# Attention outputs kept with features on partitions, and an output projection taken unit by unit

## The chip, the cores and the metric

The kernel runs on one core of a Trainium2 chip, in one launch. The metric is the device time of the launch in microseconds; the median of three runs is given. Engines are named TensorE (PE; its weight loads PEld), VectorE (DVE), ScalarE (ACT), GpSimd (POOL) and SyncE (SP), which issues most DMAs. All data is float32.

## The reference

Two layers, 512 tokens of 1024 features. Each layer mixes tokens in four head groups of 4 heads by 64 channels, normalizes each group's 256 channels by their root mean square, projects with w_out, adds to x, and then applies a mixture of 32 experts (top 2).

```python
for l in range(DEPTH):
    h = rms_norm(x, attn_norm[l])
    x = x + mixer(h, ...)                 # below
    h = rms_norm(x, ffn_norm[l])
    x = x + hier_moe(h, ...)              # router, 2 of 32 experts, silu(t@w_gate)*(t@w_up) @ w_down

# mixer
proj = h @ w_in                           # 1024 -> 2668
o_a = stick_breaking_attention(...)       # group A
o_b = banded_attention(... window 128, sinks)          # group B
o_c = nsa_attention(...)                  # group C: gate0*o_cmp + gate1*o_slc + gate2*o_win
o_d = mla_attention(...)                  # group D
o = jnp.stack([o_a, o_b, o_c, o_d], axis=2)            # 4 groups of 256
o = rms_norm(o, out_norm.reshape(4, 256)).reshape(B, S, 1024)
return o @ w_out
```

## The kernel before, in words

Tokens come in four tiles t of 128. x stays in SBUF as (token, tile, feature). The kernel has an instruction list per engine, written by hand, and counting semaphores between them (`after(ins, name)` counts up, `wait_ge(..., at(name, n))` waits). No scheduler moves anything: the order is that of the Python loops.

**Attention.** After the projection by w_in and the norms of q and k, 46 *rounds* run in a software pipeline `for U in range(-2, NRD + 3)`, one loop per engine. A round is one tile of queries i for a *pair* of heads p of a kind: 8 rounds of A (stick breaking), 8 of B, 2 of cmp, 8 of slc, 8 that alternate win (pair 0) and lat (which transposes group D's q and k), 4 of win (pair 1), 8 of D. TensorE does in iteration U `scores(U+2)`, `turn(U)` (transposes of probabilities), `turn_back` of a pair that ended with round U-2, and `values(U-1)`. VectorE does `logits(U+2)` or `stick(U+1)`, then `head_out(U-2)`. ScalarE does the copies out of PSUM and the exponentials. PSUM banks: 0 to 3 scores, 4 and 5 turned probabilities, 6 the values of a pair with features on partitions (two heads of 64) and 512 tokens in the row, 7 for turning them back.

**A pair's output.** When a pair's four rounds are done, ScalarE copies bank 6 to oT, TensorE transposes it in four pieces of 128x128 into bank 7 (`turn_back`, L731), and VectorE (`head_out`, L1287 to L1307) computes f = gate / denominator for each token and head in a few ops of 8 columns and multiplies bank 7 by it into xoc, with tokens on partitions. Groups A to C are squared and summed by ScalarE during later rounds (`sum_group`).

**The end of attention.** After the last round ScalarE sums group D's squares, VectorE makes the mean, GpSimd the power -0.5 (L1506), VectorE the product. GpSimd has meanwhile done the same for groups A to C together (L1552, L1555, a product of 4x768 columns). TensorE waits for both (`og_rdy`, `o_rdy`), transposes all of xoc back in 32 pieces (L558), copied out with the gain g_out by ScalarE and VectorE. Then the projection: 8 halves of 512 columns, each 8 matmuls over k (L780), added to x by VectorE (L1359); between them a finished tile of x is transposed for the experts (L577) and its router logits made (L774).

**Weights.** SyncE's queue loads w_out (4 MB, into ring slots 2 and 3) when all of kind win are done, in one DMA, and behind it experts 0 and 1. Expert 4 follows after the last `turn_back`, experts 2 and 3 after the last projection matmul, expert 5 after the normalized x is written out, expert 6 and on as slots come free. Small parameters of a layer (`params`, 23 DMAs) are loaded at the start, and for layer 1 in layer 0 between routing and expert 6. A matmul of float32 shows as two instructions in the trace, a transpose as one.

## Time and profile before

| | us |
|---|---|
| median of 3 runs | 1405.04 (1404.22 to 1405.08) |
| the profiled execution | 1404.35 |
| its span, first to last instruction | 1402.4 |
| TensorE busy | 1182.6 (84%) |
| VectorE busy | 442.1 (32%) |
| ScalarE busy | 315.5 (22%) |
| GpSimd busy | 244.3 (17%) |
| TensorE on the chain that ended last | 64% |
| DMA on that chain | 18% |

The chain of waits goes back from the last instruction, at each step to what released it. The span is two layers of some 700 us: projection by w_in, attention, output projection, routing, experts. In the first layer attention lies at about 207 to 330 us and the output projection at 348 to 410. The experts are TensorE's at first and wait for the weights of w_up in their second half (15% of the chain).

### The profile page before, as it was taken

To read this page: it belongs to the slowest core of one execution; us is meant where nothing else is said; L and a number is where in the kernel's file an instruction comes from. 1 tells how busy PE (TensorE), PEld (TensorE's weight loads), DVE (VectorE), ACT (ScalarE), POOL (GpSimd) and SP (SyncE) were. 2 spreads that over 40 slices of the span, in tenths; PEclk is the share of its full clock that TensorE was granted. 3 is DMA by queue.
4 is the path that set the end of the run, shared out by engine and by line. 5 is a ranking of instruction groups with operands and counts; after the bars stand their busy time and mean duration, and the time that the engine had idled before them with its cause. 6 is when DMAs were issued, how large, how long until landed. Compare 5 with 4: busy or idle time off the path is not lost.

```text
span 1402.4 us, 17522 instructions
## 1 busy us (share of the span) xinstructions
PE 1182.6 (84%) x6878; PEld 702.4 (50%) x6878; DVE 442.1 (32%) x1019; ACT 315.5 (22%) x923; POOL 244.3 (17%) x219
## 2 busy tenths in 40 slices
PE   4999998796985998788879999788969589987783
PEld 2555565464454554444445566455645455544441
DVE  1111228664124221111230211677531422211123
ACT  2111136574120000000020111466811200000000
POOL 0110000702001222221110110043010033222210
PEclk9999999898996999999979999989989689999997
DMA  6321400018037999999752151000540769999995
GB/s 206 113 90 45 103 1 1 1 36 355 15 134 236 374 379 394 392 386 387 309 205 90 54 124 15 0 1 1 216 174 31 299 245 387 387 385 392 391 375 197
DMA packets 84319, 278.12 MB, mean 198 GB/s; under 512 B 20095, under 2 KB 42623, under 8 KB 66572
## 3 DMA queue, kind: packets, MB, share of 16 engines
q1 hardware_dynamic: 71628, 251.21, 48.2%
q0 software_dynamic: 11456, 21.58, 4.7%
q10 hardware_dynamic: 1152, 4.19, 0.7%
q8 instruction: 56, 0.92, 0.3%
q14 instruction: 27, 0.22, 0.0%
HBM read 271.12 MB, written 23.11 MB: 210 GB/s over the span
## 4 chain that ended last, share of the span: by engine, by line
PE 64%; DMA 18%; DVE 6%; SPq 6%; issue 3%; ACT 2%; POOL 1%; POOLq 0%; DVEq 0%; ACTq 0%
PE ps L586 21%; DMA arena<-in_moe_w_up 15%; PE ps L818 10%; PE ps L780 8%; SPq L465 5%; PE ps L688 4%; PE ps L830 3%; PE ps L721 3%; PE ps L706 3%; PE ps L810 3%; PE ps L558 2%; DMA arena<-expert_out 1%; DVE arena L1275 1%; PE ps L774 1%; SPq L454 1%
## 5 line engine op out<-in xcount | busy, mean ns | idle before, releaser
L818 PE MATMUL ps<-arena,hT 128*64 128x256 f32 x2048 | 270.1, 397 | 57.5 <-DMA arena<-in_moe_w_up 55.7
L586 PE MATMUL ps<-arena,hT 128*128 128x384 f32 (+1 forms) x896 | 295.7, 491 | 4.9 <-ACT hT L889 4.6
L586 PEld LDWEIGHTS ps<-arena,hT 128*128 128x128 f32 x896 | 171.8, 193 | 120.3 <-issue 10.7
L818 PEld LDWEIGHTS ps<-arena,hT 128*64 128x64 f32 x2048 | 136.3, 140 | 164.3 <-DMA arena<-in_moe_w_up 86.2
L889 ACT ACTIVATE sq<-ps 128x128 f32<-128x128 f32 x128 | 35.6, 278 | 503.1 <-PE ps L824 279.2
L1566 POOL DMA_INDIRECT expert_out<-sq,to_row x64 | 65.0, 1016 | 362.2 <-DVE sq L1467 320.2
L1456 DVE TENSOR_TENSOR hT<-ps,g_ffn 128x512 f32<-128x512 f32 x66 | 45.6, 692 | 258.5 <-PE ps L810 258.5
L830 PE MATMUL ps<-arena,sq 128*64 128x512 f32 x512 | 120.8, 592 | 0.9 <-ACT sq L889 0.9
L780 PE MATMUL ps<-arena,hT 128*128 128x512 f32 x256 | 112.3, 594 | 1.8 <-ACT hT L889 1.8
L889 ACT ACTIVATE arena<-ps 128x512 f32<-128x512 f32 (+4 forms) x234 | 92.8, 446 | 78.0 <-PE ps L706 20.8
L1506 POOL TENSOR_TENSOR rs<-ss,neghalf 128x8 f32<-128x8 f32 (+4 forms) x14 | 36.9, 2637 | 338.7 <-DVE ss L1110 338.7
L688 PE MATMUL ps<-arena 64*128 64x256 f32 (+7 forms) x320 | 74.0, 485 | 10.3 <-DVE hT L1244 6.7
L780 PEld LDWEIGHTS ps<-arena,hT 128*128 128x128 f32 x256 | 47.7, 190 | 57.6 <-issue 55.5
L706 PE MATMUL ps<-con,hT 128*128 128x128 f32 x376 | 62.7, 294 | 13.8 <-DVE hT L1276 12.4
L889 ACT ACTIVATE hT<-hT,mrow 128x256 f32<-128x256 f32 (+3 forms) x128 | 67.9, 536 | 11.6 <-DVE mrow L1264 11.4
L1467 DVE COPY sq<-ps 128x512 f32<-128x512 f32 x64 | 44.2, 691 | 77.0 <-PE ps L830 77.0
L706 PEld LDWEIGHTS ps<-con,hT 128*128 128x128 f32 x376 | 42.7, 146 | 46.2 <-DVE hT L1276 22.0
L810 PE MATMUL ps<-con,hT 64*128 64x64 f32 x400 | 54.8, 280 | 9.9 <-DMA hT<-expert_in,of_token 9.9
L810 PEld LDWEIGHTS ps<-con,hT 64*128 64x128 f32 x400 | 47.8, 200 | 30.1 <-issue 19.9
L1561 POOL DMA_INDIRECT hT<-expert_in,of_token x50 | 48.2, 965 | 73.5 <-DVE of_token L1441 47.4
L830 PEld LDWEIGHTS ps<-arena,sq 128*64 128x64 f32 x512 | 36.8, 137 | 46.6 <-issue 37.7
L889 ACT ACTIVATE arena<-ps,rsx 128x384 f32<-128x384 f32 (+3 forms) x40 | 17.8, 481 | 183.5 <-PE ps L586 183.5
(213 smaller groups left out, 1097.2 us busy)
## 6 DMA issues: line engine op xcount, KB each, us to landing
arena<-in_moe_w_gate SPq DMA_DIRECT2D x64, 1024.0 KB, 21.8
arena<-in_moe_w_up SPq DMA_DIRECT2D x64, 1024.0 KB, 26.2
arena<-in_moe_w_down SPq DMA_DIRECT2D x64, 1024.0 KB, 25.4
arena<-in_w_in SPq DMA_DIRECT2D x12, 1536.0 KB, 7.3
arena<-in_w_out SPq DMA_DIRECT2D x2, 4096.0 KB, 13.3
arena<-expert_out SPq DMA_DIRECT2D x8, 1024.0 KB, 8.1
arena<-in_nsa_cmp_w SPq DMA_DIRECT2D x4, 1024.0 KB, 14.8
expert_in<-arena ACTq DMA_DIRECT2D x8, 512.0 KB, 2.9
```

What stands on the lines that cost most here:

```text
L465: sp.dma_start(dst, src).then_inc(s_[s], 16)
L586: ins = mm(ps[:, t, 0:n], hTc[:, k, t * P:(t + 1) * P], win[c % 2][:, k, 0:n], start=k == 0, stop=k == KC - 1)
L688: after(mm(ps[:, banks[side], 0:n], q_of(kind, p, i, side), k_of(kind, p, i, n, side), start=True, stop=True), "scores")
L706: ins = nc.tensor.transpose(ps[:, 4 + side, c0:c0 + P], prb[(2 * U + side) % 4][:, c0:c0 + P], ident)
L780: ins = mm(ps[:, j % 3, :], hTc[:, k, j // 2 * P:(j // 2 + 1) * P], w_o[:, k, j % 2 * 512:(j % 2 + 1) * 512], start=k == 0, stop=k == KC - 1)
L810: ins = nc.tensor.transpose(ps[:, 4 + s % 2, k * S:(k + 1) * S], xe[s % 4][:, k::KC], con[0:S, C_ID:C_ID + S])
L818: ins = mm(ps[c * S:(c + 1) * S, 2 + s % 2, 0:FH].rearrange("p (g f) -> p g f", g=2), xeT[s % 2][:, k, :], ring_gu[s % NRING][:, :, k, c * ...
L830: ins = mm(ps[hf * S:(hf + 1) * S, (0, 6)[s % 2], :], aT[:, s % 2, c, :], ring_d[s % NRING][:, c, hf * 512:(hf + 1) * 512], start=c == 0, ...
L889: return nc.scalar.activation(out_, in_, f, **kw)
L1456: return V.tensor_tensor(xeT[s], ps[:, 4 + s, :].rearrange("p (k s) -> p k s", k=KC), bc(g_ffn[:, :].unsqueeze(2), [P, KC, S]), ALU.mult)
L1561: pool.indirect_dma_start(xe[e % 4], None, xn_rows, bass.IndirectOffsetOnAxis(ap=of_token[0:S, e:e + 1], axis=0), bounds_check=T - 1, oob_ ...
L1566: pool.indirect_dma_start(y_rows, bass.IndirectOffsetOnAxis(ap=to_row[:, e:e + 1], axis=0), ye[e % 4], None, bounds_check=4 * T - 1, oob_i ...
```

## The change

Outputs of attention stay with features on partitions, in `oc` (chunk k of 8: two heads; 512 tokens). Group A's pairs are copied there with the gain by ScalarE. For the others VectorE computes the factor f in `factors`, an iteration earlier; TensorE spreads it (`spread`): eight matmuls whose stationary operand is one column of f broadcast to 64 columns and whose moving operand is the identity, so that bank 7 holds f of a token in all 64 rows of a head. VectorE multiplies oT by bank 7 (`apply`). Squares are taken by ScalarE of whole chunks, and summed over features by TensorE (`group_sums`, eight matmuls with a single column of ones). GpSimd multiplies chunks 2 to 7 by the gain and takes the power -0.5 group by group. The norm's factor is a number per token and group, so it goes behind the projection: the projection is cut into 32 units (tile, half, group) of two matmuls, and VectorE adds each to x times that factor. Units of groups A to C of tiles 0 and 1 stand first; the first two ahead of the last values. w_out is loaded in eight DMAs of 64 partitions, in the order of heads; out_norm in four small ones, turned with the position table. The normalized x goes through two buffers.

Diff, cut to its core:

```diff
-                load(w_o, a["w_out"][bass.ds(l, 1)].rearrange("o (p k) n -> p (o k) n", k=KC), "wout_in")
+                for g in range(4):
+                    for side, r in enumerate(HALVES):
+                        load(w_o[r, 2 * g:2 * g + 2, :], by_chunk(a["w_out"][bass.ds(l, 1)], g, side), "wout_in")
...
-                (g_out[:, :], of("out_norm").rearrange("o (p k) -> p (o k)", k=KC)),
+                *[(cpos[CMP_L + 2 * g:CMP_L + 2 * g + 2, :].rearrange("p (s c) -> p s c", s=2),
+                   of("out_norm").rearrange("o (g p s c) -> g (o p) s c" if g in (0, 3) else "o (g s p c) -> g (o p) s c", g=4, p=2, s=2)[g])
+                  for g in range(4)],
...
+        SUMS_AT = {R_GRP_A + 3: 0, R_GRP_B + 5: 1, R_GRP_C + 4: 2}
+        units = [(t, h, g) for t in (0, 1) for g in range(3) for h in range(2)] + [(0, h, 3) for h in range(2)]
+        units += [(2, h, g) for g in range(3) for h in range(2)] + [(1, h, 3) for h in range(2)]
+        units += [(3, 0, 0), (3, 1, 0), (3, 0, 1)] + [(2, h, 3) for h in range(2)]
+        units += [(3, 1, 1), (3, 0, 2), (3, 1, 2)] + [(3, h, 3) for h in range(2)]
...
-                def turn_back(pp):
-                    pe.wait_ge(s_["oT_rdy"], at("oT_rdy", pp + 1))
-                    for t in range(NT):
-                        ins = nc.tensor.transpose(ps[:, 7, t * P:(t + 1) * P], oT[pp % 2][:, t * P:(t + 1) * P], ident)
+                def spread(U):
+                    q = out_no(U)
+                    pe.wait_ge(s_["fac_rdy"], at("fac_rdy", q + 1))
+                    if q:
+                        pe.wait_ge(s_["head_out"], at("head_out", q))
+                    for t in range(NT):
+                        for side in range(2):
+                            c = 2 * t + side
+                            ins = mm(ps[HALVES[side], 7, t * P:(t + 1) * P], den2[:, c:c + 1].broadcast_to([P, HD]), ident, start=True, stop=True)
+                def group_sums(g):
+                    pe.wait_ge(s_["osq_rdy"], at("osq_rdy", 2 * g + 2))
+                    for t in range(NT):
+                        for p in range(2):
+                            ins = mm(ps[:, 7, t:t + 1], osq[p][:, t * P:(t + 1) * P], ones[:, 0:1], start=p == 0, stop=p == 1)
+                def unit(n):
+                    t, h, g = units[n]
+                    if n == 0:
+                        pe.wait_ge(s_["wout_in"], at("wout_in", 128))
+                    if n >= 3:
+                        pe.wait_ge(s_["wo_ev"], at("wo_ev", n - 2))
+                    for p in range(2):
+                        ins = mm(ps[:, n % 3, :], oc[:, 2 * g + p, t * P:(t + 1) * P], w_o[:, 2 * g + p, h * 512:(h + 1) * 512], start=p == 0, stop=p == 1)
...
+                    if U == NRD:
+                        unit(0)
+                        unit(1)
+                    if 0 <= U - 2 and scaled_out(U - 2):
+                        spread(U - 2)
                     if has_values(U - 1):
                         values(U - 1)
...
-                    transposes([xoc[:, t, k::KC] for t in range(NT)], P, G_O[k % 2] + k // 2, k % 2, step=k // 2)
+                for n in range(2, NU):
+                    unit(n)
+                    if n == 6:
+                        group_sums(3)
+                    if n + 1 in TURN_AFTER:
+                        t = TURN_AFTER[n + 1]
+                        pe.wait_ge(s_["wo_ev"], at("wo_ev", unit_done(t)))
+                        turn_tile(t, G_H)
...
-                    after(V.tensor_tensor(xs, xs, ps[:, j % 3, :], ALU.add), "wo_ev")
+                    after(V.scalar_tensor_tensor(xs, ps[:, n % 3, :], rs[:, 32 + 4 * t + g:33 + 4 * t + g], xs, ALU.mult, ALU.add), "wo_ev")
...
-                og = xo[:, :].rearrange("p (t g c) -> p t g c", t=NT, g=4)[:, :, 0:3, :]
-                after(G.tensor_tensor(og, og, by_group(rs).unsqueeze(3).broadcast_to([P, NT, 3, 256]), ALU.mult), "og_rdy")
+                for g in range(1, 4):
+                    gain_of(2 * g)
+                    gain_of(2 * g + 1)
+                    root_of_group(g)
```

TensorE's queue at the end of attention, before. L688 are scores, L706 turned probabilities, L721 values, L731 `turn_back`, L558 the 32 transposes, L780 the projection, L577 a tile's turn:

```order
L731 MATMUL ps<-con,arena 128x128 x4
L721 MATMUL ps<-arena,sq 64x128 x2
L706 MATMUL ps<-con,hT 128x128 x6
L721 MATMUL ps<-arena,sq 64x128 x4
L706 MATMUL ps<-con,hT 128x128 x8
L721 MATMUL ps<-arena,sq 64x128 x14
L731 MATMUL ps<-con,arena 128x128 x4
L558 MATMUL ps<-con,arena 128x128 x32
L780 MATMUL ps<-arena,hT 128x512 x24
L577 MATMUL ps<-con,x 128x128 x8
```

The same place after the change. L743 are turned probabilities, L758 values, L772 `spread`, L784 `group_sums`, L799 the units, L614 a tile's turn:

```order
L772 MATMUL ps<-con,den 64x128 x8
L758 MATMUL ps<-arena,sq 64x128 x2
L743 MATMUL ps<-con,hT 128x128 x6
L758 MATMUL ps<-arena,sq 64x128 x4
L743 MATMUL ps<-con,hT 128x128 x8
L758 MATMUL ps<-arena,sq 64x128 x6
L799 MATMUL ps<-arena 128x512 x4
L758 MATMUL ps<-arena,sq 64x128 x8
L772 MATMUL ps<-con,den 64x128 x8
L799 MATMUL ps<-arena 128x512 x10
L784 MATMUL ps<-ones,sq 128x1 x8
L799 MATMUL ps<-arena 128x512 x18
```

The 32 transposes are gone; two units stand ahead of the last values, and 14 matmuls of units and group D's sums stand where TensorE waited.

GpSimd's queue behind the rope products (L1538 to L1547), before:

```order
L1546 TENSOR_TENSOR arena<-arena 128x4x4x16
L1547 TENSOR_TENSOR arena<-arena 128x4x4x16
L1552 TENSOR_TENSOR rs<-ss,neghalf 128x4x3
L1555 TENSOR_TENSOR arena<-arena,rs 128x4x768
L1506 TENSOR_TENSOR rs<-ss,neghalf 128x4
```

The same place after, where cposT holds the gains (L1604):

```order
L1624 TENSOR_TENSOR arena<-arena 128x4x4x16
L1625 TENSOR_TENSOR arena<-arena 128x4x4x16
L1604 TENSOR_SCALAR arena<-arena,cposT 128x512 x2
L1576 TENSOR_TENSOR rs<-ss,neghalf 128x4
L1604 TENSOR_SCALAR arena<-arena,cposT 128x512 x2
L1576 TENSOR_TENSOR rs<-ss,neghalf 128x4
L1604 TENSOR_SCALAR arena<-arena,cposT 128x512 x2
L1576 TENSOR_TENSOR rs<-ss,neghalf 128x4
```

One product of 4x768 columns became six of 512, two for each of groups B, C and D, each pair followed by the group's power.

## Rows read from the trace of the kernel before

**Rows 1.** Windows; columns: stretch, length, busy PE PEld DVE ACT POOL, PEclk, DMA, GB/s.

```profile
222.00:249.00 27.00, 25.24 (x226) 16.62 (x226) 22.54 (x63) 20.37 (x69) 2.80 (x1) 0.92 0.01 2
249.00:272.00 23.00, 15.32 (x88) 9.00 (x86) 17.93 (x38) 10.91 (x36) 22.37 (x16) 0.75 0.00 1
272.00:300.00 28.00, 27.61 (x250) 19.64 (x246) 17.74 (x59) 20.17 (x66) 1.30 (x2) 0.96 0.00 1
300.00:330.00 30.00, 29.32 (x236) 20.03 (x232) 15.07 (x54) 24.47 (x79) 1.88 (x1) 1.00 0.59 242
```

**Rows 2.** Windows at the end of attention, same columns.

```profile
320.00:330.00 10.00, 9.40 (x87) 6.48 (x85) 3.76 (x12) 7.83 (x26) 1.88 (x1) 1.00 0.97 408
330.00:340.00 10.00, 0.69 (x6) 0.42 (x4) 5.54 (x5) 2.30 (x9) 6.74 (x3) 0.79 1.02 421
340.00:350.00 10.00, 7.85 (x37) 6.76 (x38) 4.16 (x5) 2.75 (x4) 0.00 (x0) 0.70 0.55 224
```

**Rows 3.** Chain of waits from 300 to 345: start us, us, what.

```profile
328.12 2.29 POOL rs L1552
...
330.48 5.33 POOL arena L1555
335.81 5.45 issue
```

**Rows 4.** Timeline: start, us, engine line op out<-in xcount [idle before <-releaser].

```profile
328.13 1.90 PE L721 MATMUL ps<-arena,sq 128*64 128x128 f32 x28
...
331.42 4.40 DVE L1297 TENSOR_SCALAR den<-den 128x8 f32<-128x8 f32 x1 [3.38 <-PE ps L731]
...
338.88 1.02 POOL L1506 TENSOR_TENSOR rs<-ss,neghalf 128x4 f32<-128x4 f32 x1 [3.08 <-DVE ss L1110]
...
341.26 6.00 PE L558 MATMUL ps<-con,arena 128*128 128x128 f32 x32 [9.87 <-issue]
```

**Rows 5.** Chain of waits, output projection; last row timeline, an eviction.

```profile
348.15 20.84 PE ps L780 x48
...
402.68 6.87 PE ps L780 x16
409.55 1.71 PE ps L774 x16
...
409.59 0.69 DVE L1359 TENSOR_TENSOR x<-x,ps 128x512 f32<-128x512 f32 x1 [6.40 <-PE ps L780]
```

**Rows 6.** Chain of waits from 262 to 300.

```profile
265.46 4.32 issue
...
278.28 1.03 PE ps L721 x16
...
280.95 0.44 PE ps L731 x4
```

**Rows 7.** Timeline, GpSimd and VectorE side by side.

```profile
265.52 3.42 POOL L1539 TENSOR_TENSOR arena<-arena,g_qk 128x1536 f32<-128x1536 f32 x1
265.74 3.22 DVE L1301 TENSOR_TENSOR den<-den,gates 128x8 f32<-128x8 f32 x1
```

**Rows 8.** Timeline; page's DMA issues (KB, us to landing); windows around nsa_cmp_w1.

```profile
311.51 0.33 SPq L465 DMA_DIRECT2D arena<-in_w_out  x1
...
arena<-in_w_out SPq DMA_DIRECT2D x2, 4096.0 KB, 13.3
...
arena<-in_nsa_cmp_w SPq DMA_DIRECT2D x4, 1024.0 KB, 14.8
...
830.00:832.00 2.00, 2.00 (x7) 1.14 (x6) 0.91 (x2) 0.00 (x0) 1.57 (x1) 1.00 1.05 396
836.00:838.00 2.00, 2.00 (x8) 1.21 (x7) 0.00 (x0) 0.00 (x0) 0.00 (x0) 1.00 1.17 175
```

**Rows 9.** Timeline, issue of g_out for layer 1; chain of waits at the start.

```profile
436.44 0.43 SPq L454 DMA_DIRECT2D g_out<-in_out_norm  x1
...
21.85 3.27 DMA w_rt<-in_moe_w_expert
```

More of the change, by code:

```diff
@@ L295, in params, with by_chunk @@
             ]
+        def by_chunk(rows, g, side):
+            order = "o (g p s c) n -> s g c (o p) n" if g in (0, 3) else "o (g s p c) n -> s g c (o p) n"
+            return rows.rearrange(order, g=4, p=2, s=2, c=HD)[side, g]
         def late_params(l):
@@ L332, in build @@
         G_LAT = (11, 9)
[L333 to L334 removed]
+        G_H = (13, 12)
         def group_of(j):
```

254 lines of the change are left out of this document (134 added, 120 removed).

## The prediction

> **What bounds the kernel now.** I read the granted clock and busy shares by stretch first, then the chain of waits, then single instructions around the end of attention, then the DMAs. The profiled execution took 1404.35 us (span 1402.4), 0.7 us under the median of 1405.04. Times below are of the first layer's end of attention; the second layer repeats it 686 us later.
>
> - From 272 to 330 us TensorE is busy 27.6 of 28 and 29.3 of 30 us [rows 1]: the rounds of branches C and D are TensorE's, and an instruction added there costs its full time. From 249 to 272 us it is busy 15.3 of 23 us: VectorE and GpSimd set the pace there.
> - From 330 to 340 us it is busy 0.7 us [rows 2]. The chain steps [rows 3]: a `pow` on GpSimd (2.3), the product of three groups by their factor on GpSimd (5.3), then 5.45 us that the view calls issue. The instructions explain those [rows 4]: VectorE's 8-column op stood from 331.4 for 4.40 us, to the end of the GpSimd product; then came group D's squares, its mean, `pow`, product, and 32 transposes from 341.26, on a granted clock of 0.70 in that stretch.
> - The output projection starts at 348.15 and its last unit ends at 409.55 [rows 5], 61.4 us: 128 instructions of 128x512 (16 take 6.87 us, so 54.96 us), route logits of tiles 0 and 1 (2 x 1.71) and three turns of a tile (the rest, 3.0 us).
> - What follows (routing, experts) starts from that last unit: the ring slots 2 and 3 are loaded after it. An earlier end moves all of it.
>
> **What is taken from the end of attention.** Before, TensorE finishes the values of the last round but one at about 328.9 (12 of the 28 instructions that begin at 328.13 [rows 4]); from there to 409.55 are 80.6 us. Now the queue holds from that point: two units of the projection, the last values, the spread matmuls of the last pair, the remaining 30 units with the turns and logits, and group D's sums. Summed from rows:
> - the projection with turns and logits, as before: 61.4 (64 matmuls in both);
> - the last values, 16 instructions of 64 columns: 1.03 [rows 6];
> - one spread, 8 matmuls on halves of a bank, the same shape as those values: 1.03;
> - group D's sums, 8 matmuls with a full 128-column load and one moving column. No row has one moving column; the nearest are the route logits, 16 instructions in 1.71 us [rows 5], which are set by the load. I take 1.71, between 0 and 1.71.
>
> Together 65.2 us, so the last unit ends at 394.1: **15.5 us less per layer**. The 32 transposes, the big GpSimd product and the drop of the clock go. Group D's own chain (copy, product, square, gain, sums, `pow`) is behind 12 units, 20.6 us; its parts are 0.7 us each on VectorE and ScalarE and about 1 us on GpSimd, at most 7, so nothing is late there. An eviction takes 0.69 [rows 5] and there are now 32 of them instead of 8; a unit keeps TensorE for 1.72, so VectorE follows, cost nothing. If that cover failed, each unit would cost the difference.
>
> **What is added ahead of it.** In the rounds, 12 turns of 4 transposes (0.44 each [rows 6]) become 10 spreads (1.03), and three group sums (1.71) appear. By stretch, without the last pair:
> - up to 249 us: minus two turns of group A (0.88), plus one spread in place of a turn (0.59), plus one sum (1.71): +1.4.
> - 249 to 272 us: three spreads. TensorE waits 4.32 us there before a turn [rows 6], while VectorE's 8-column product takes 3.22 us beside a GpSimd product of 3.42 [rows 7]. GpSimd's own queue sets that moment, so two of the three spreads disappear in the wait and one stands behind it: +0.5 (between 0 and 1.8).
> - 272 to 330 us: five spreads in place of turns (2.95) and two sums (3.42), 6.4. TensorE has 1.1 us idle there [rows 1]. I take +5.8 (5.3 to 6.4).
>
> Sum **+7.7 per layer**, between 6.7 and 9.6. ScalarE does 8 squares of 512 columns in place of 16 of 256 with their accumulator reads, beside TensorE: nothing. GpSimd gets six products of 128x512 by a gain; at the price of its product of 3072 columns (5.33) one is 0.9 us [rows 3]. They collide with VectorE's small ops at most once each: nothing taken, up to 5.3 per layer kept for the range.
>
> **The load of w_out.** It is issued at 311.51 [rows 8], and the first unit of the projection now stands 17.4 us behind that; with the spreads and the sum that are added in between (0.59 + 0.59 + 1.71) 20.3 us. Until now it had 36.6, to 348.15. One load to 128 partitions landed in 13.3 us; now there are eight, each to 64 partitions. The nearest row is nsa_cmp_w1, two loads to 64 partitions: while they run the DMAs move 175 GB/s, where a load to 128 partitions moves 396 [rows 8]. The same rate makes 4.19 MB/175 = 24.0 us, plus the 2.7 that 13.3 holds over 4.19 MB/396, so 26.7, a stall of 6.4 us; at the rate of the old load there is no stall. The w1 loads are in runs of 512 bytes, these in 4 KB, so I stay below the row: 23.3 us, **a stall of 3 us per layer**, range 0 to 6.4. Units 0 and 1 stand ahead of the last values, so the stall moves everything behind them. The expert loads queued behind it were through by 350 [rows 2] and may end 10 us later, since nothing asks for them before the last unit.
>
> The Trainium skill (SBUF — State Buffer, "Door 1: The DMA port swizzle") says that partitions 0 to 63 reach only 8 of 16 ports, and that transfers to two disjoint halves serialize; it speaks against splitting this load. By its asymptote of 218 GB/s and 2 us fixed the load would take an estimated 21.2 us and the stall be 0.9; by its 196 GB/s measured at 1 MiB 23.4 and 3.1. The trace's 175 agrees in kind and is lower.
>
> **Parameters.** g_out's one DMA becomes four small ones. SP is busy 0.43 us with such an issue [rows 9] and the start of the program waits for the last parameter (21.85 us in the chain [rows 9]): three more are +1.35 us. The same list is issued again ahead of expert 6 of layer 0, from where the weight stream runs to the end of the layer: +1.35. Together **+2.7**.
>
> **Sum.** 2 x (15.5 - 7.7 - 3.0) - 2.7 = 6.9 us faster: 1404.35 - 6.9 = 1397.5 profiled, 1398 for the median.
>
> **Rivals.**
> 1. *The load is no stall and the additions are partly covered.* Halves follow each other in one queue and the old load's rate holds; the added TensorE work is at its lower bound. 2 x (15.5 - 6.7) - 2.7 = 14.9, or 1390; with the sums at half their price 1385. For it: 4 KB runs, VectorE's wait before round 30 is shortened. Against: TensorE's 98%.
> 2. *Half-partition load, full price.* Stall 6.4: 2 x (15.5 - 7.7 - 6.4) - 2.7 = 0: 1405, no change. For it: 175 GB/s on the same partitions. Against: the runs are eight times longer.
> 3. *The factor chain on VectorE becomes the wait* (slower). A spread needs VectorE's small SBUF-only ops to be done, where the old turn needed only ScalarE's copy; and GpSimd now has six gain products in those rounds and at the end, each of which can hold such an op, as the 3.22 and 4.40 us show [rows 4, 7]. Price 6 x 0.9 = 5.3 per layer: 2 x (15.5 - 7.7 - 3 - 5.3) - 2.7 = -3.7, or 1409. It decides from 3.5 us per layer on. For it: TensorE has no slack in those rounds. Against: the factors are computed a round early, and only the gains of B and C fall in the rounds.
> 4. *The tail isn't covered.* Group D's factor arrives only after unit 12 and TensorE waits. With 7 us of chain against 20.6 that needs a hidden order on GpSimd; each us late is one us per layer; at 5 us 1408.
>
> **How the numbers follow.** Forecast 0.45 (1393 to 1402), rival 1 0.22, rival 2 0.15, rival 3 0.12, rival 4 0.06. A measurement of this kernel can tell 0.2% (2.8 us) from no change. Faster: forecast and rival 1, 0.67; within: most of rival 2 and edges, 0.14; slower: rivals 3 and 4 and the worst of 2, 0.19. Range: rival 1's lower part at 1386, rival 3 at 1409.
>
> **What would show it.** The first unit of the projection at about 341 (328.9 + 7.7 + 1.35 + 3.0) at granted clock 1.0, with what released it (a DMA means the stall); the last unit of layer 0 ending near 406.1 (409.55 - 4.8 + 1.35); spreads at 1.03 and sums at 1.71 per eight matmuls; no TensorE gap over 1 us between units 2 and 31; load of w_out landing in 21 to 27 us; first projection matmuls of the layer 1.35 later. Wrong if TensorE stands before spreads for fac_rdy, if the sums cost far less than 1.71, or if the load stalls over 6 us.

## The result

The changed kernel takes 1413.74 us, the median of 4 runs (1412.72 to 1414.90); the kernel before took 1405.06 in the same comparison. The ratio is 1.0061, with a 95% interval of 1.0043 to 1.0079: it is slower by 0.6%, some 8.7 us. The forecast of 1398 and its range, 1386 to 1409, were wrong, and so was the sign.

One run of e5 below took 2241 us and one of the kernel before 1797, in a slower state of the chip; no comparison uses them.

The profiled execution took 1413.51 us (before 1404.35), its span 1411.7. The busy times of the kernel after, from its page:

```profile
span 1411.7 us, 18282 instructions
...
PE 1210.3 (86%) x7166; PEld 719.9 (51%) x7166; DVE 462.6 (33%) x1057; ACT 306.5 (22%) x867; POOL 253.7 (18%) x233
```

TensorE is busy 27.7 us more than before, although the 64 transposes at the end of attention are gone and the projection has as many matmuls as before. That time went into the rounds: into sums and spreads, and into matmuls that ran at the lower clock. The windows of rows 1, now of the kernel after (stretch, length, busy PE PEld DVE ACT POOL, PEclk, DMA, GB/s):

```profile
222.00:249.00 27.00, 24.46 (x179) 15.71 (x179) 18.76 (x51) 18.21 (x54) 1.02 (x1) 0.82 0.00 1
249.00:272.00 23.00, 16.20 (x140) 10.73 (x138) 16.58 (x36) 10.54 (x34) 20.72 (x11) 0.81 0.01 1
272.00:300.00 28.00, 25.51 (x216) 17.74 (x218) 14.91 (x49) 15.09 (x48) 9.94 (x10) 0.88 0.00 1
300.00:330.00 30.00, 28.75 (x260) 20.12 (x256) 18.79 (x61) 19.71 (x62) 1.57 (x1) 1.00 0.11 25
```

Two numbers stand out against [rows 1]: TensorE issues 179 matmuls in the first stretch where it had issued 226, and its granted clock is 0.82 there and 0.88 from 272 to 300, where it had been 0.92 and 0.96.

**The end of attention did what was forecast.** The chain of waits of the kernel after, from the first unit (L799) to the last; L758 are the last values, L784 group D's sums, L614 a tile's turn, L839 the route logits:

```profile
349.33 3.86 PE ps L799 x8
353.19 1.02 PE ps L758 x16
354.21 0.87 PE ps L772 x16
355.08 8.84 PE ps L799 x20
363.93 1.68 PE ps L784 x16
365.61 15.56 PE ps L799 x36
...
409.70 5.15 PE ps L799 x12
```

There is no piece of waiting between 349.33 and the end of the last unit at 414.85. That is 65.5 us where [rows 3, 5] had 80.6, so 15.1 us less per layer (forecast 15.5).

**The rounds lost more than that.** The first unit starts at 349.33. The same point was at 328.9 before, and attention itself starts 0.6 us later (208.34 after 207.75): 19.8 us were added in front of it, where I had summed 7.7 and a stall of 3. With 2 x (15.1 - 19.8) - 0.6 = -10.0 the two numbers give the measured -9.2 of the profiled executions.

Where the 19.8 arise is best seen by the start of a round's scores, counted from the first scores of the layer. The table holds for each kernel how much later that is than in the kernel before (first layer / second layer, us). Round 13 is the first behind group A's sums; rounds 16 and 22 stand at 247 and 271 us in the kernel before, at the two ends of the stretch that VectorE and GpSimd pace; 45 is the last round, and its scores are not the end: one spread and some values still come before the first unit. The e-kernels are the experiments below.

| kernel | round 13 | round 16 | round 22 | round 26 | round 45 |
|---|---|---|---|---|---|
| after | 2.2 / 2.0 | 5.3 / 5.1 | 9.1 / 8.9 | 11.7 / 11.4 | 16.8 / 16.5 |
| e1 squares late | 2.3 / 2.0 | 4.3 / 6.8 | 8.9 / 9.1 | 11.5 / 11.6 | 14.1 / 14.2 |
| e2 wide sums | 2.7 / 2.5 | 3.1 / 2.9 | 3.3 / 3.1 | 4.4 / 4.1 | 9.5 / 9.2 |
| e3 late, wide | 2.1 / 1.7 | 2.6 / 2.2 | 2.0 / 5.7 | 3.5 / 6.8 | 6.2 / 9.4 |
| e4 late, wide, early load | 2.1 / 2.2 | 2.5 / 2.6 | 2.0 / 6.3 | 3.4 / 7.4 | 6.0 / 10.0 |
| e5 late, early load | 2.2 / 2.1 | 7.0 / 4.0 | 9.3 / 8.6 | 11.9 / 11.1 | 14.5 / 13.8 |
| e6 wide, early load | 2.1 / 1.7 | 2.5 / 2.1 | 2.0 / 7.2 | 3.5 / 8.2 | 8.6 / 13.3 |
| e7 e3 with one load | 2.0 / 1.8 | 2.4 / 2.2 | 6.0 / 5.8 | 7.1 / 6.8 | 9.7 / 9.4 |
| e8 e4 without gains | 2.2 / 2.1 | 2.7 / 2.6 | 6.4 / 6.3 | 7.5 / 7.4 | 10.1 / 10.0 |
| e9 e4 with a quarter of each sum | 1.0 / 0.4 | 1.5 / 0.9 | 0.7 / 1.1 | 0.5 / 0.8 | 1.7 / 2.1 |
| e10 e5 with a quarter of each sum | 0.6 / 1.0 | 1.1 / 1.4 | 0.3 / 0.7 | 0.0 / 0.2 | 1.2 / 1.5 |
| e11 e4 with double spreads | 2.4 / 1.9 | 3.7 / 3.2 | 10.5 / 7.3 | 12.5 / 9.2 | 17.7 / 14.4 |
| e12 e4 with added squares | 1.0 / 1.6 | 1.5 / 2.0 | 1.6 / 1.2 | 5.7 / 6.2 | 7.5 / 7.9 |

Each line of the table is one execution, and between rounds 16 and 22 it carries an uncertainty of its own. e3 and e7 have the same instructions up to the load of w_out at 316 us, and still the first layer of e3 is 2.0 us late at round 22 and that of e7 6.0. So a difference of up to 4 us at round 22 or later is no proof of an edit; the columns up to 16, and the growth from 26 to 45, don't have this. That growth is 2.6 to 2.7 us in both layers of e1, e3, e4, e5, e7 and e8, and 5.1 in both of after, e2 and e6, the kernels with the squares in their old place.

**First suspect, the clock (theory C).** Group A's sums start at 242.47 in the kernel after. The window behind them, of the kernel after:

```profile
243.00:251.00 8.00, 8.00 (x45) 5.36 (x46) 3.28 (x15) 3.44 (x15) 1.22 (x2) 0.57 0.00 1
```

and the same window of the kernel before:

```profile
243.00:251.00 8.00, 8.00 (x90) 5.83 (x88) 6.61 (x25) 7.34 (x31) 4.80 (x1) 1.00 0.01 3
```

TensorE is busy all 8 us in both. It does 45 matmuls in the one and 90 in the other, at a mean granted clock of 0.57: from 243.9 to 250.8 it is granted 1.2 GHz instead of 2.4. It was busy before the fall as well, with rounds of group B and then with eight matmuls of one moving column. The clock fell again for 3.4 us behind group B's sums (284.9 to 288.3), and in the same places of the second layer. Group C's and D's sums have the same form (334.82 and 363.93), and behind them the granted clock stayed at 1.00 (336 to 346 and 350 to 375).

**Second suspect, ScalarE's queue (theory Q).** The chain of waits of the kernel after around the spread of win's second pair (L772); L1371 and L1372 are the product and the sum of VectorE's `apply`:

```profile
327.81 1.05 PE ps L772 x16
328.95 0.70 DVE sq L1371
329.67 0.70 DVE arena L1372
...
331.55 0.89 ACT hT L953 x3
...
332.95 1.07 PE ps L743 x8
```

The chain leaves TensorE after the spread and comes back 4.1 us later. The timeline of the kernel after shows what ScalarE does meanwhile (last bracket: idle before, and what ended it):

```profile
330.40 0.63 ACT L953 ACTIVATE sq<-arena 128x512 f32<-128x512 f32 x1 [2.11 <-DVE arena L1372]
...
330.93 0.71 ACT L953 ACTIVATE hT<-hT,mrow 128x512 f32<-128x512 f32 x1
...
332.95 0.74 PE L743 MATMUL ps<-con,hT 128*128 128x128 f32 x5 [0.96 <-ACT arena L953]
```

ScalarE stood 2.11 us for VectorE's sum, because the square of a finished chunk (sq<-arena) is ahead of the round's exponentials (hT<-hT,mrow) in its queue. The exponentials had nothing to do with that sum, and TensorE waited for them. After D's first spread it is the same again, from 342.74 to 346.11. TensorE was idle for a part of the two stretches only, 0.96 and 1.78 us, since it had other work queued for the rest.

**Third, the load of w_out (theory L).** The eight issues of the kernel after, and the time from an issue to its landing:

```profile
L499 SPq DMA_DIRECT2D arena<-in_w_out x8: 596/607/609, 325.5 to 330.0; - x8
...
DMA to landing us min/median/max: 5.0/11.0/18.5
```

The eighth is issued at 330.0 and lands 18.5 us later, at 348.5, which is 23.0 us behind the first. TensorE comes for w_out at 349.33. The load is 0.8 us early: it is no wait here, and it becomes one as soon as the rounds behind its issue get shorter by more than that.

### The profile page after: what moved, and what is told of

Its sections match the earlier page's. It is cut to its first block, busy times and chain, and to the rows that moved or that the text cites. A ratio compares the mean times of both kernels' runs of the same rounds, so it can differ in the third digit from the quotient of the medians.

```text
span 1411.7 us, 18282 instructions
## 1 busy us (share of the span) xinstructions
PE 1210.3 (86%) x7166; PEld 719.9 (51%) x7166; DVE 462.6 (33%) x1057; ACT 306.5 (22%) x867; POOL 253.7 (18%) x233
## 4 chain that ended last, share of the span: by engine, by line
PE 66%; DMA 17%; DVE 7%; SPq 5%; issue 2%; ACT 2%; POOLq 0%; ACTq 0%; DVEq 0%
PE ps L623 21%; DMA arena<-in_moe_w_up 15%; PE ps L882 11%; PE ps L799 8%; PE ps L725 4%; SPq L499 3%; PE ps L758 3%; PE ps L894 3%; PE ps L743 3%; PE ps L874 3%; PE ps L772 2%; DVE arena L1340 1%; DMA arena<-expert_out 1%; SPq L488 1%; PE ps L784 1%
## 5 line engine op out<-in xcount | busy, mean ns | idle before, releaser
L882 PE MATMUL ps<-arena,hT 128*64 128x256 f32 x2048 | 278.6, 407 | 51.2 <-DMA arena<-in_moe_w_up 49.4
L623 PEld LDWEIGHTS ps<-arena,hT 128*128 128x128 f32 x896 | 171.2, 193 | 120.0 <-issue 9.7
L882 PEld LDWEIGHTS ps<-arena,hT 128*64 128x64 f32 x2048 | 139.8, 143 | 161.6 <-DMA arena<-in_moe_w_up 79.6
L953 ACT ACTIVATE sq<-ps 128x128 f32<-128x128 f32 (+1 forms) x132 | 37.8, 287 | 505.4 <-PE ps L888 281.6
L953 ACT ACTIVATE arena<-ps 128x128 f32<-128x128 f32 (+3 forms) x230 | 90.8, 443 | 117.2 <-PE ps L743 39.2
L799 PE MATMUL ps<-arena 128*128 128x512 f32 x256 | 113.9, 598 | 0.0
L1576 POOL TENSOR_TENSOR rs<-ss,neghalf 128x4 f32<-128x4 f32 (+4 forms) x20 | 43.1, 2155 | 378.4 <-DVE ss L1175 378.4
L725 PE MATMUL ps<-arena 64*128 64x256 f32 (+7 forms) x320 | 76.4, 501 | 14.2 <-DVE hT L1309 11.3
L743 PE MATMUL ps<-con,hT 128*128 128x128 f32 x376 | 66.6, 307 | 21.0 <-DVE hT L1341 10.7
L799 PEld LDWEIGHTS ps<-arena 128*128 128x128 f32 x256 | 47.6, 192 | 54.9 <-issue 54.9
L743 PEld LDWEIGHTS ps<-con,hT 128*128 128x128 f32 x376 | 45.2, 153 | 56.0 <-DVE hT L1341 21.3
L1427 DVE SCALAR_TENSOR_TENSOR x<-ps,rs,x 128x512 f32<-128x512 f32 x64 | 47.7, 750 | 66.0 <-PE ps L799 61.1
```

Source lines behind the costliest of these rows:

```text
L623: ins = mm(ps[:, t, 0:n], hTc[:, k, t * P:(t + 1) * P], win[c % 2][:, k, 0:n], start=k == 0, stop=k == KC - 1)
L725: after(mm(ps[:, banks[side], 0:n], q_of(kind, p, i, side), k_of(kind, p, i, n, side), start=True, stop=True), "scores")
L743: ins = nc.tensor.transpose(ps[:, 4 + side, c0:c0 + P], prb[(2 * U + side) % 4][:, c0:c0 + P], ident)
L799: ins = mm(ps[:, n % 3, :], oc[:, 2 * g + p, t * P:(t + 1) * P], w_o[:, 2 * g + p, h * 512:(h + 1) * 512], start=p == 0, stop=p == 1)
L882: ins = mm(ps[c * S:(c + 1) * S, 2 + s % 2, 0:FH].rearrange("p (g f) -> p g f", g=2), xeT[s % 2][:, k, :], ring_gu[s % NRING][:, :, k, c * ...
L953: return nc.scalar.activation(out_, in_, f, **kw)
```

## The experiments

Each is compared with the kernel before, run on the same chip in turn. The time is a median, in brackets the ratio to before with its 95% interval. They ran on four chips, so a difference between two experiments is that of their ratios, times 1405 us; by the two intervals it is uncertain by some 0.25%, or 3.5 us. For orientation, the kernel after stands at 1413.74 (1.0061).

**e1, the squares behind the exponentials.** ScalarE's block of squares moves from ahead of the exponentials to behind them and the copies, in the same iteration.

```diff
-                    if 0 <= U - 3 and squared_late(U - 3):
-                        act.wait_ge(s_["head_out"], at("head_out", out_no(U - 3) + 1))
-                        square(chunk_of(U - 3), oc[:, chunk_of(U - 3), :])
...
                     if 0 <= U < NRD:
                         copy_probs(U)
+                    if 0 <= U - 3 and squared_late(U - 3):
+                        act.wait_ge(s_["head_out"], at("head_out", out_no(U - 3) + 1))
+                        square(chunk_of(U - 3), oc[:, chunk_of(U - 3), :])
```

> The changed kernel with one edit: ScalarE's square of a finished chunk stands behind that iteration's exponentials and copies instead of ahead of them. Theory Q (a queue): the square waits for VectorE's product, which waits for the spread, and the exponentials behind it in ScalarE's queue make TensorE stand 4.1 us after the spread of win's second pair and 3.4 us after that of D's first. Then about 3 us twice per layer go. But the first unit then stands only 23.8 - 6 = 17.8 us behind the issue of w_out, which landed after 20.0 us, so about 2 us per layer come back as a wait on that load: 1413.7 - 12 + 4 = about 1406, with both TensorE gaps under 1 us. Rival W (the work): what costs is the added TensorE work itself, 9.6 us per layer, and TensorE would wait for something else in those places: 1412 to 1414.

Measured 1414.14 (1.0059, 1.0039 to 1.0080): no gain. By the number alone theory Q would be dead. The chain of waits of this kernel says otherwise:

```profile
336.33 1.02 PE ps L772 x16
337.36 0.22 PE ps L758 x4
...
339.99 0.81 PE ps L758 x12
340.80 3.83 issue
344.62 5.30 PE ps L799 x8
```

The waits behind the spreads are gone: TensorE goes from L772 straight on to values. The last round comes 2.7 and 2.3 us earlier than in the kernel after. But the first unit now stands for 3.83 us (2.51 in the second layer), with every piece of TensorE's and ScalarE's work done: it waits for w_out, the eighth part of which lands at 344.5 (issued 325.8, 18.7 us). And the wait costs more than its length. Behind it the first two units take 5.30 us, where they take 3.63 in e4 below, at half the clock in this window of e1:

```profile
344.60:348.00 3.40, 3.38 (x4) 1.50 (x5) 0.00 (x0) 0.00 (x0) 0.00 (x0) 0.51 1.01 419
```

The gain had gone into the next wait.

**e2, wide sums.** The sums multiply by 128 columns of ones instead of one, and the mean reads every 128th column of the bank.

```diff
-                            ins = mm(ps[:, 7, t:t + 1], osq[p][:, t * P:(t + 1) * P], ones[:, 0:1], start=p == 0, stop=p == 1)
+                            ins = mm(ps[:, 7, t * P:(t + 1) * P], osq[p][:, t * P:(t + 1) * P], ones[:, :], start=p == 0, stop=p == 1)
...
-                    after(mean(ss[:, 32 + g:48:4], ps[:, 7, 0:NT], 256), "ms_rdy")
+                    after(mean(ss[:, 32 + g:48:4], ps[:, 7, 0:T:P], 256), "ms_rdy")
```

> The changed kernel with one edit: the group sums multiply by 128 columns of ones instead of one (the same sum in 128 columns, one of which is read). Theory C (the clock): the granted clock falls to 1.2 GHz from 243.9 to 250.8 us in the middle of the first group sums and again from 284.9 to 288.3 behind the second, because these matmuls move one column. With 128 columns eight matmuls should take about the same 1.7 us (as eight values or logits do), the clock stays at 2.4 GHz there, the four rounds of B behind take 7 us instead of 13, and 4 to 5 us per layer go: 1404 to 1406. Rival: the clock falls for what TensorE did before the sums (the waits of the stick rounds), so the low stretch stays where it is and the time is 1413 to 1416.

Measured 1402.24 (0.9982, 0.9965 to 1.0000): 11 us less for 128 times the columns. The group row of the sums, eight of them in two layers, first in the kernel after, then in e2 with its window behind the first sum (of a group row: busy, mean ns, idle before):

```profile
L784 PE MATMUL ps<-ones,sq 128*128 128x1 f32 x128 | 16.0, 255 | 0.0
```

```profile
L784 PE MATMUL ps<-ones,sq 128*128 128x128 f32 x128 | 16.2, 280 | 0.0
...
243.00:251.00 8.00, 8.00 (x74) 5.71 (x74) 5.12 (x23) 6.17 (x26) 1.79 (x2) 1.00 0.01 3
```

The sums themselves took the same time. What changed is what follows: the granted clock stays at 1.00 where it had been 0.57, and in the table round 16 comes at 3.1 instead of 5.3, round 26 at 4.4 instead of 11.7. TensorE is as busy before the window in both kernels (6.18 and 5.99 of the 7 us from 236 on), so idleness before the sums is not what differs. 11 us are more than the 8 to 10 that had been expected.

**e3, both edits.**

> Both edits. If theories Q and C are separate, the gains add up to 10 or 11 us per layer, less the wait on w_out, which grows with them: the load takes 20.0 us from its first issue and the first unit would stand 16 to 18 us behind it, so 2 to 4 us per layer are lost there: 1396 to 1400. If they are one cause, the result is that of the better one alone, about 1405.

Measured 1401.24 (0.9964, 0.9947 to 0.9981), slower than expected. The chain of waits of this kernel shows the stall (in the second layer it is 2.55 us):

```profile
335.65 3.76 issue
339.41 5.37 PE ps L799 x8
```

The first part of w_out is issued at 316.1 and the rounds are done 19.5 us later, at 335.65. The issues of this kernel:

```profile
L499 SPq DMA_DIRECT2D arena<-in_w_out x8: 595/607/615, 316.1 to 320.7; - x8
...
DMA to landing us min/median/max: 5.1/11.8/18.6
```

320.7 and 18.6 are 339.3, and the first unit starts at 339.41.

**e4, both and the load of w_out earlier**, behind the scores of the last win round instead of behind its values.

```diff
-                sp.wait_ge(s_["pv"], at("pv", upto(has_values, R_GRP_C, 1)))
+                sp.wait_ge(s_["scores"], at("scores", n_scores(R_GRP_C, 1)))
                 for g in range(4):
                     for side, r in enumerate(HALVES):
                         load(w_o[r, 2 * g:2 * g + 2, :], by_chunk(a["w_out"][bass.ds(l, 1)], g, side), "wout_in")
+                sp.wait_ge(s_["pv"], at("pv", upto(has_values, R_GRP_C, 1)))
```

> Both edits, and the eight loads of w_out are issued three rounds earlier (behind the scores of the last round of win instead of behind its values; its place in SBUF is free by then). The load then has over 23 us and the first unit waits for nothing: 2 to 4 us per layer faster than with both edits alone, 1391 to 1394, 0.8 to 1.0% under the kernel before. If the load was no limit, the same as with both edits.

Measured 1394.09 (0.9913, 0.9896 to 0.9930): as expected, and 11 us faster than the kernel before. In its chain of waits the first unit (L800) follows the values (L759) directly:

```profile
333.90 0.81 PE ps L759 x12
334.70 3.63 PE ps L800 x8
```

**e5 and e6, each suspect alone in the clean kernel.** e5 is e4 with the one-column sums back; e6 is e4 with the squares back ahead of the exponentials.

> Late squares and the early load of w_out, with the one-column sums kept. Two theories say nearly the same number from different sides. Load: the late squares alone gave 1414.1 and stood 3.8 us per layer in front of the first unit for w_out; without that stall 1414.1 - 7.6 = 1406.5. Clock: the version with wide sums, late squares and early load gave 1394.1, and one-column sums cost 11.5 to 13 over wide ones, so 1405.5 to 1407. Rival W: the one-column sums cost that much only because they push other waits together; with the queue and the load clear they cost their own 1.7 to 2.3 us three times a layer less what wide ones cost, near nothing, and the time is 1395 to 1398. In the trace: stretches at the granted clock of 1.2 GHz behind the sums of groups A and B again, and no gap before the first unit.

> Wide sums and early load, with the squares where the change put them, ahead of the exponentials. Wide sums alone gave 1402.2 and waited 1.2 us per layer for w_out, so about 1399.8 if nothing else moves. Theory Q (ScalarE's square waits for VectorE's product, the exponentials stand behind it, TensorE waits after two spreads, 2.9 to 3.4 us each, of which about half is made good by nothing): against 1394.1 with late squares it is slower by 5 to 7 us, 1399 to 1401. Rival W: the gaps after the spreads are taken from waits that would be there anyway, 1394 to 1396.

Measured: e5 1403.66 (0.9986, 0.9969 to 1.0004), e6 1403.96 (0.9987, 0.9969 to 1.0004). Against e4 the one-column sums cost 0.73% or 10.3 us, and the squares' place 0.74% or 10.4; the two together, 20.7, are what lies between the kernel after and e4, 20.8. e5 is a little faster than the 1405.5 to 1407 expected. The low clock is there again behind e5's first sums, and it lasts longer than in the kernel after:

```profile
243.90:254.10 10.20, 10.20 (x56) 6.59 (x57) 4.18 (x19) 5.48 (x20) 4.54 (x2) 0.50 0.01 2
```

With rival W of e5 the sums would have cost near nothing; it is out. The length of the low stretch behind group A's sums differs by kernel and layer, and the table follows it. Where it is 3.4 us long (e1's first layer, e5's second) round 16 is 4.3 and 4.0 us late, at 6.9 us (after, both) 5.3 and 5.1, at 10.2 us (e1's second, e5's first) 6.8 and 7.0, and without one (e2, e3, e4, e6) 2.1 to 3.1. So it is the lower clock that costs, and not something else in the one-column form.

e5 against e1 also gives the price of the load's place, 0.73% or 10.3 us, where 7.6 had been read as the stall. By the rows of e1 it is 3.83 and 2.51 us of stall and 1.7 in each layer of slower first units, 9.7 together.

For e6 the sign is theory Q's, but 5 to 7 us were expected. In its table row 2.6 and 3.3 us stand at the last round, which makes 5.9 for two layers. The wait behind D's first spread comes after the scores of that round, where the table no longer sees it. From these scores to the first unit, in e6 and then in e4:

```profile
331.14 1.91 PE ps L726 x4
...
339.79 3.63 PE ps L800 x8
```

```profile
327.89 1.91 PE ps L726 x4
```

That is 8.65 us in e6 and 6.81 in e4, where the first unit starts at 334.70: 1.8 us more, and 1.8 in the second layer too. With them the trace places 9.6 us of the 10.4, all but 0.9 of it behind round 26. Nor did e6 gain on e2, as expected from the 1.2 us that e2 waited for w_out in its first layer: its second layer is 4.1 us later than e2's at round 26, in the stretch where the same instructions differ by as much.

**e7, one load to 128 partitions.** e3 with w_out loaded as before the change. The rows of w_out stand in another order than the heads, so the projection's numbers are others.

```diff
-                for g in range(4):
-                    for side, r in enumerate(HALVES):
-                        load(w_o[r, 2 * g:2 * g + 2, :], by_chunk(a["w_out"][bass.ds(l, 1)], g, side), "wout_in")
+                load(w_o, a["w_out"][bass.ds(l, 1)].rearrange("o (p k) n -> p (o k) n", k=KC), "wout_in")
```

> Late squares and wide sums with w_out loaded by the one DMA of before to 128 partitions, issued at the late place (about 316 us). The rows of w_out then stand in another order than the heads do, so the projection's numbers are others; every instruction and byte is the same. Theory L (the load's shape makes the stall): it lands in 13 to 14 us instead of 20, ahead of the last values, the gap of 3.8 us before the first unit goes in both layers, and the time is 1401.2 - 7.5 = 1393.7. Rival: the experts' loads or the queue set it, not the shape: 1400 to 1402, with the gap still there.

Measured 1393.19 (0.9911, 0.9891 to 0.9930), against 0.9964 for e3: with one load to 128 partitions the stall is gone. The edit changes three things at once, the partitions, the number of DMAs (one for eight) and the length of a run in memory (eight rows of w_out on a partition, where the half loads have one row of 4 KB at a time); it does not separate them. The rows of this kernel, DMA and chain of waits:

```profile
arena<-in_w_out SPq DMA_DIRECT2D x2, 4096.0 KB, 12.9
...
337.72 0.81 PE ps L756 x12
338.52 3.63 PE ps L797 x8
```

The eight half loads run at these rates in the kernel after (the last column):

```profile
335.00:337.00 2.00, 2.00 (x18) 1.87 (x18) 0.00 (x0) 0.90 (x4) 0.00 (x0) 1.00 1.01 213
...
339.00:341.00 2.00, 2.00 (x12) 0.92 (x7) 0.62 (x3) 1.61 (x5) 1.04 (x1) 1.00 1.05 227
...
347.00:349.00 2.00, 2.00 (x16) 1.59 (x15) 0.00 (x0) 1.19 (x2) 0.00 (x0) 0.50 0.99 395
```

213 to 227 GB/s while w_out runs, and 395 as soon as the experts' loads to 128 partitions follow, with the DMA engines at a busy share of about 1 in both. The 20 us in the expectation were read off these rates; the landings above say 23.0. The Trainium skill (SBUF — State Buffer, "Door 1: The DMA port swizzle") gives 218 GB/s as the asymptote of a load to 64 partitions, and the estimate made from it for all of w_out was 21.2 us. In its rate the trace agrees with that, and not with the 175 GB/s of nsa_cmp_w1 [rows 8]; in its landing it is 1.8 us later.

**e8, the gain products away.** e4 with GpSimd's six products by the gain cut from 512 columns to one, so the gain is left out of the rest.

```diff
-                    after(G.tensor_scalar(oc[:, k, :], oc[:, k, :], g_out[:, k:k + 1], None, ALU.mult), "og_rdy")
+                    after(G.tensor_scalar(oc[:, k, 0:1], oc[:, k, 0:1], g_out[:, k:k + 1], None, ALU.mult), "og_rdy")
```

> Late squares, wide sums, early load, and GpSimd's six products by the gain shortened from 512 columns to one, so that out_norm is left out of all other columns of groups B to D. Theory N: the products (1.56 us each) lie beside TensorE and hold no one; 1393 to 1395, the same as 1394.1. Rival G (they hold VectorE's small operations in the rounds of branch D, my rival 3 of the prediction): each of six costs up to its 1.56, 2 to 5 us a layer, so 1384 to 1390.

Measured 1394.91 (0.9919, 0.9900 to 0.9939), the same as e4. From round 22 to round 45, where the gains of groups B and C fall, e8 loses 3.7 us in each layer and e4 4.0 and 3.7. The gain products cost nothing that can be seen, though one takes 1.56 us and not the 0.9 of the estimate.

**e9 and e10, a quarter of each sum.** e4 and e5 with the sums' loop over tiles cut to tile 0 and its factor used for all tiles.

```diff
-                    for t in range(NT):
+                    for t in range(1):
                         for p in range(2):
```

> Late squares, wide sums, early load (1394.1), with two of a group sum's eight matmuls: only tile 0 is summed and its factor is used for all four tiles, so the norm of the other tiles is another. A wide sum took 2.05 us in that trace, so each loses about 1.5 us. Theory P (TensorE sets the pace around every sum, as my prediction had it): 4 sums x 1.5 x 2 layers = 12 us less, 1382. Rival H (part of the sums lies in waits that are there anyway, above all group B's, in front of rounds that VectorE and GpSimd pace): 6 to 9 less, 1385 to 1388.

> Late squares, early load, one-column sums (1403.9), again with only two of the eight matmuls, tile 0's factor used for all tiles. Its partner is the same version with wide sums of one tile. Theory C (a row of eight matmuls that move one column is what the granted clock falls behind, two are not enough for it): the clock stays as in the wide partner, and the two times agree within 2 us. Rival S (one-column sums cost for another reason than the clock, such as a dependence of the mean on them): the gap of about 10 us stays, or a quarter of it if it goes by the count.

Measured: e9 1377.17 (0.9809, 0.9772 to 0.9846), e10 1377.19 (0.9778, 0.9740 to 0.9817). With other factors the router sends tokens elsewhere, so the experts' part of these times isn't comparable with e4, and only the table is used. It shows two things. Wide and narrow agree within 0.6 us in every column, where e5 is 8.5 and 3.8 us behind e4: two one-column matmuls in a row don't do what eight do. The window of e10 behind its first sums has the full clock:

```profile
243.00:251.00 8.00, 8.00 (x93) 5.93 (x94) 4.78 (x20) 6.73 (x27) 4.59 (x2) 1.00 0.01 3
```

And the sums are on TensorE's path. All eight wide sums took 16.2 us in e4 and the shortened ones 5.5 in e9, so one shrank by 1.3. Round 16, behind one sum, comes 1.0 and 1.7 us earlier, and from 26 to 45, across another, 1.4 and 1.3 are gained: about the sum's own time. The whole of the last round moved by 4.3 and 7.9, against 4.0 for three sums; what is more than that lies between rounds 16 and 26, and the executions differ there by as much without an edit.

**e11, double spreads.** e4 with the eight matmuls of a spread issued twice.

```diff
-                    for t in range(NT):
+                    for t in [*range(NT), *range(NT)]:
                         for side in range(2):
```

> Late squares, wide sums, early load (1394.1), with each spread done twice over; the outputs are the same. Ten spreads of 1.03 to 1.05 us per layer. By my prediction's account two of the three in the stretch that VectorE and GpSimd pace are free and the rest are on TensorE's path: 8 x 1.04 x 2 = 16.6 more, 1410.7. Rival F (no wait covers them, since the spread's result is what VectorE and the next rounds wait for): 20.8 more, 1415. Rival H (more lies in waits than I counted): under 12 more, below 1406.

Measured 1411.94 (1.0051, 1.0033 to 1.0069): 1.38% or 19.4 us above e4, between my account of 16.6 and the full price of 20.8. The group rows of the spread in e4 and in e11 (busy, mean ns, idle before):

```profile
L773 PE MATMUL ps<-con,den 128*64 128x128 f32 x320 | 24.4, 301 | 8.2 <-DVE den L1363 8.2
```

```profile
L773 PE MATMUL ps<-con,den 128*64 128x128 f32 x640 | 42.2, 288 | 5.1 <-DVE den L1363 5.1
```

TensorE's added work was 17.8 us, 0.89 a spread. Three spreads stand between rounds 26 and 45, and there e11 loses 5.2 us in either layer where e4 loses 2.6: 0.87 for each added spread, so behind round 26 all of it is on the path. Up to round 26 the added cost is 9.1 us in the first layer and 1.8 in the second, with the same instructions; how much of the spreads before it a wait covers is not settled by this run.

**e12, squares added first.** e4, where GpSimd adds the two squared chunks of a group and a sum is four matmuls instead of eight; all is computed.

```diff
-                        for p in range(2):
-                            ins = mm(ps[:, 7, t * P:(t + 1) * P], osq[p][:, t * P:(t + 1) * P], ones[:, :], start=p == 0, stop=p == 1)
+                        ins = mm(ps[:, 7, t * P:(t + 1) * P], osq[0][:, t * P:(t + 1) * P], ones[:, :], start=True, stop=True)
...
+                def add_squares(g):
+                    pool.wait_ge(s_["osq_rdy"], at("osq_rdy", 2 * g + 2))
+                    after(G.tensor_tensor(osq[0], osq[0], osq[1], ALU.add), "osq_one")
```

> Late squares, wide sums, early load (1394.1), and GpSimd adds a group's two squared chunks (one sum of 128x512) before TensorE sums them, so that a group sum is four matmuls instead of eight; everything is computed. Theory P (from two matmuls instead of eight: TensorE sets the pace around the sums, and the saving in the rounds was about the sums' own time or more): 1.0 us x 4 sums x 2 layers = 8 less, 1386, and 1384 if the waits between 250 and 272 us stay shorter as they did there. Rival G: GpSimd's sum, some 1.8 us, holds a small operation of VectorE or comes late for TensorE at group B's sums, where GpSimd's queue is long: 1 to 2 us each, 1390 to 1394, no gain.

Measured 1388.38, the lowest median of a kernel that computes all, but the runs lie from 1387 to 1398 and the ratio of 0.9903 has an interval of 0.9871 to 0.9934 that holds e4's 0.9913. It beats both kernels of this case; whether it beats e4 isn't settled. Part of why is seen in the group row of its sums:

```profile
L784 PE MATMUL ps<-ones,sq 128*128 128x128 f32 x64 | 10.0, 305 | 5.4 <-POOL sq L1608 5.4
```

TensorE gets 6.2 us shorter sums (e4's took 16.2) and waits 5.4 us for GpSimd, in two pieces, one in each layer at group B's sums, where GpSimd still has a gain product in front of the addition. Rival G is right there, and theory P at the other sums.

## Why the prediction was wrong, step by step

- **What is taken from the end: right.** 15.1 us against 15.5. The last unit ends 65.5 us after the last values but one (65.2 summed), without a gap. VectorE's evictions (0.75 us each, 0.69 taken) stayed behind the units.
- **What is added ahead of it: wrong, and this is the step that failed.** 7.7 us per layer were summed and 19.8 measured. Up to round 16 it was 5.3 against 1.4; from there to round 22, at 271 us, 3.8 more against 0.5; from there on 10.7 against 5.8. Two things make up most of the difference. The sentence on the sums bounded their price between 0 and 1.71 by the time of the eight matmuls. Their time was near that, 1.7 to 2.3 us, but what they do to the matmuls behind them, the granted clock at half, was not in the sum: 10.3 us for both layers by e5 against e4. The sentence "ScalarE does 8 squares of 512 columns in place of 16 of 256 with their accumulator reads, beside TensorE: nothing" compared the work and not its place. The old squares stood behind the exponentials and copies of their iteration; the new one waits ahead of them in ScalarE's queue for a result of VectorE that waits for the spread, and TensorE waits for the exponentials. e6 against e4 prices that at 10.4 us for both layers, of which the trace places 9.6.
- **What is left of that step once both are mended:** e4's last round is 6.0 and 10.0 us late, a mean of 8.0, against 7.7. That the mean fits is partly luck. Up to round 16, from there to 22 and behind it 1.4, 0.5 and 5.8 us had been summed; e4 shows 2.5, -0.5 and 4.0 in its first layer and 2.6, 3.7 and 3.7 in its second. The terms of the first and the last stretch miss in opposite directions, and why is open.
- **Stretch 249 to 272.** It was taken as GpSimd's, hiding two of three spreads. In the kernel after VectorE's small operations stand twice behind GpSimd's large products, in its timeline:

```profile
256.31 2.79 POOL L1616 TENSOR_TENSOR arena<-arena,rs 128x1536 f32<-128x1536 f32 x1
256.52 2.85 DVE L1309 TENSOR_TENSOR hT<-hT,mrow 128x248 f32<-128x248 f32 x1
259.18 3.48 POOL L1617 TENSOR_TENSOR arena<-arena,g_qk 128x1536 f32<-128x1536 f32 x1
...
260.34 2.35 DVE L1308 TENSOR_SCALAR mrow<-mrow 128x8 f32<-128x8 f32 x1
...
263.19 0.80 PE L725 MATMUL ps<-arena 64*128 64x128 f32 x4 [5.64 <-DVE hT L1309]
```

  TensorE stands 5.64 us for them. How much is lost there is not fixed by the program: e3, e4 and e6 differ from layer to layer by 3 to 5 us at round 26 with the same instructions, and e3 and e7 by 4 us at round 22 in the same layer. That it hangs on which operation is caught is argued from this timeline and not shown, as it was not tried to move GpSimd's products.
- **The load of w_out: the duration was right, the stall was not there.** 23.3 us to land were taken and 23.0 measured; the 23.3 was a choice below the 26.7 of the nearest row, not read off one, so its closeness is partly luck. In the kernel after the first unit comes 23.8 us behind the issue and not 20.3, because the sums and the spreads in between bring two waits with them, so the stall of 3 is zero. With the rounds mended it is there: 3.8 us in the first layer of e1 and e3, where the rounds end 19.5 us behind the issue, and 2.5 in the second.
- **Parameters: too high.** The four small loads of out_norm take 1.25 us of SyncE instead of 1.35 for three more, but the first projection matmul that waits for them came 0.8 later, and behind expert 6 nothing came later: the last unit of the first layer is 5.3 us behind before and the second layer's attention starts 4.4 behind. 0.6 to 0.8 in all against 2.7.
- **The rivals.** Rival 3 had the right sign and a nearby number, 1409, by another mechanism: not the gains (e8) but the queue of ScalarE and the clock. Of its sign, a TensorE that stands before spreads for VectorE's factor, the trace of the kernel after has 3.7 us in each layer (L1362), in place of the 4.32 before a turn that were there already [rows 6]; that wait is not new. Rivals 1 and 2 assumed the rounds' sum and fell with it. Rival 4, a late group D factor, didn't happen. The list of rivals asked of VectorE and GpSimd what a new wait would hold; ScalarE, to which the change gave a new wait too, was not asked.

## What to carry to other kernels

When an instruction moves to another producer, ask for each in-order queue what stands behind its wait, also where its own work gets smaller: here a 0.63 us square ahead of the exponentials made what follows 2.5 us later behind one spread and 1.8 behind another. Bound a new form of matmul not by its own duration alone but by the granted clock in the window behind it, and let the trace decide between a narrow form and a wide one of the same work. When a wait is taken away and the time stays, look in the chain for the next one before giving up the theory: e1 alone would have refuted a cause that was there. And before one execution's trace is read for a difference of a few microseconds, look how far two executions of the same instructions lie apart at that point.

## What the runs showed of the hardware that was not expected

- Eight float32 matmuls with a full 128-column load took the same time with one moving column as with 128 (255 and 280 ns for one instruction), so a sum by a single column saves nothing; and behind the narrow ones of groups A and B the granted clock was at 1.2 GHz for 3.4 to 10.2 us, behind the wide ones it stayed at 2.4. Behind the narrow ones of groups C and D it stayed at 2.4 as well, and two narrow ones in a row didn't bring it down (e10). That the form makes the difference at A and B is shown by two pairs (after and e2, e5 and e4); what in it does so, and why not at C and D, is open.
- TensorE's wait of 3.83 us before the first unit in e1 was followed by 3.4 us at 1.2 GHz, in which two units took 5.30 us instead of 3.63.
- The loads of w_out to 64 partitions in runs of 4 KB moved 213 to 227 GB/s, the experts' to 128 partitions 395, at the same busy share of the DMA engines; all of w_out landed in 23.0 us as eight half loads and in 12.9 as one to 128 partitions.
- GpSimd multiplied 128x512 by a column in 1.56 us, beside 1.28 for adding two tiles of that size (e12); its product of 128x3072 had taken 5.33 [rows 3].
